# Convolution layers: norm products, pooling sums and squares moved between chunks; MLP: both products of a tile in turn for the first three tiles

**Profile.** One profiled execution on the slowest core, in us unless ns is written; L12 is line 12 of the kernel. 1 busy time (PEld: TensorE's weight loads), 2 busy tenths in 40 slices (PEclk: granted clock), 3 DMA queues, 4 the chain that ended last, 5 costly groups with the idle time before them and its releaser, 6 DMA issues.

```text
span 4414.6 us, 55518 instructions; the slowest of 8 cores (4386.6 to 4414.6 us)
## 1 busy us (share of the span) xinstructions
PE 3991.4 (90%) x21814; PEld 1751.8 (40%) x21814; DVE 2570.1 (58%) x3917; ACT 1763.4 (40%) x2498; POOL 505.4 (11%) x636
## 2 busy tenths in 40 slices
PE   4789998999998788999997989989999987899998
PEld 1333433444443333444443334334444333344443
DVE  2665556556563446666676646565656544566667
ACT  2478995111123242111245799821111333411113
POOL 2100003100012223000020000030000313310000
PEclk8899999999999899999999999999999999999999
DMA  8301101232412031232221000013242213011212
GB/s 206 71 1 29 29 10 19 48 67 48 88 29 51 22 72 27 58 72 46 56 66 37 1 1 1 10 29 67 48 88 50 48 26 84 10 29 29 34 24 96
DMA packets 62630, 202.05 MB, mean 46 GB/s; under 512 B 12576, under 2 KB 32352, under 8 KB 45216
## 3 DMA queue, kind: packets, MB, share of 16 engines
q0 software_dynamic: 28736, 163.09, 19.3%
q1 hardware_dynamic: 33632, 35.41, 2.8%
HBM read 298.72 MB, written 12.19 MB: 70 GB/s over the span
## 4 chain that ended last, share of the span: by engine, by line
PE 70%; DVE 9%; DMA 7%; ACT 6%; POOL 5%; issue 3%; SPq 1%; DVEq 0%; POOLq 0%; ACTq 0%
PE bank L187 70%; DMA ring<-wstream 4%; POOL arena L196 3%; DVE ft L193 2%; ACT ft L190 2%; DVE arena L193 2%; DVE x L199 2%; DVE ftp L193 1%; ACT pt L190 1%; ACT sq L190 1%; DMA x<-xT 1%; DVE arena L202 1%; POOL cv_rep L211 1%; SPq L211 1%; DMA cv_rep<-cv_u 1%
## 5 line engine op out<-in xcount | busy, mean ns | idle before, releaser
L187 PE MATMUL bank<-arena,ring 128*128 128x512 bf16 x11776 | 2674.2, 383 | 174.3 <-POOL arena L196 76.9
L187 PEld LDWEIGHTS bank<-arena,ring 128*128 128x128 bf16 x11776 | 1138.5, 98 | 1640.4 <-issue 161.8
L199 DVE SCALAR_TENSOR_TENSOR x<-bank,mod,x 128x512 f32<-128x512 f32 x1600 | 1176.1, 749 | 295.0 <-PE bank L187 209.2
L190 ACT ACTIVATE ft<-bank 128x512 f32<-128x512 f32 (+1 forms) x760 | 453.0, 596 | 1871.3 <-PE bank L187 1867.8
L193 DVE TENSOR_TENSOR arena<-ft 128x512 bf16<-128x512 f32 (+1 forms) x704 | 492.0, 699 | 791.8 <-ACT ft L190 788.9
L190 ACT ACTIVATE pt<-bank 128x1024 bf16<-128x1024 f32 x512 | 505.3, 1017 | 50.2 <-PE bank L187 44.8
L187 PE MATMUL bank<-arena 96*128 96x512 bf16 (+5 forms) x1760 | 426.5, 357 | 48.4 <-ACT pt L190 31.3
L211 POOL DMA_DIRECT2D ring<-wstream x130 | 69.7, 537 | 2815.3 <-PE bank L187 2727.5
L190 ACT ACTIVATE sq<-bank 128x1024 bf16<-128x1024 f32 (+2 forms) x286 | 278.6, 974 | 94.3 <-PE bank L187 94.0
L196 POOL TENSOR_SCALAR arena<-ft,der,mod 128x512 bf16<-128x512 f32 x240 | 245.3, 1032 | 511.3 <-DVE ft L193 511.3
L187 PE MATMUL bank<-pt,arena 128*128 128x512 bf16 (+5 forms) x1172 | 292.7, 360 | 4.6 <-DVE pt L193 2.4
(11 more groups left out here) (100 smaller groups left out, 1904.3 us busy)
## 6 DMA issues: line engine op xcount, KB each, us to landing
ring<-wstream POOLq DMA_DIRECT2D x130, 1024.0 KB, 10.1
x<-xT POOLq DMA_DIRECT2D x5, 2048.0 KB, 40.8
yT<-fin SPq DMA_DIRECT2D x40, 256.0 KB, 2.0
cv_rep<-cv_u SPq DMA_DIRECT2D x128, 67.5 KB, 2.1
cv_rep<-cv_u POOLq DMA_DIRECT2D x128, 67.5 KB, 2.2
arena<-arena SPq DMA_DIRECT2D x200, 32.0 KB, 1.9
cv_rep<-cv_u SPq DMA_DIRECT2D x32, 71.5 KB, 2.1
cv_rep<-cv_u POOLq DMA_DIRECT2D x32, 71.5 KB, 2.0
```

The costliest lines, as they stand in the source:

```text
L187: return self.hang(self.handle.matmul(out, lhsT=lhsT, rhs=rhs, start=start, stop=stop, skip_group_check=True))
L190: return self.hang(self.handle.activation(**kw)) if self.live else Blank()
L199: return self.hang(self.handle.scalar_tensor_tensor(**kw)) if self.live else Blank()
```

**Old kernel.**

| | us |
|---|---|
| device time, median of 3 runs | 4419.08 (4414.73 to 4419.35) |
| time of the profiled execution | 4415.65 |
| span of its slowest core, shown by the profile | 4414.6 |
| spans of the eight cores | 4386.6 to 4414.6 |
| TensorE matmuls busy | 3991.4 (90%) |
| VectorE busy | 2570.1 (58%) |
| ScalarE busy | 1763.4 (40%) |
| GpSimd busy | 505.4 (11%) |

**Task.**

```python
def rms_norm(x, g):
    xf = x.astype(jnp.float32)
    y = xf * lax.rsqrt(jnp.mean(xf * xf, axis=-1, keepdims=True) + EPS)
    return (y * g.astype(jnp.float32)).astype(x.dtype)
...
def conv_pool_mixer(h, w_in, w_dw, b_dw, ln_g, ln_b, w_grp, p_scale, w_out):
    a, gate, z = _split(h @ w_in, CONV_IN_SIZES)                     # 512 channels each
    u = a * jax.nn.sigmoid(gate)
    u = lax.conv_general_dilated(u, w_dw[:, None, :], ...) + b_dw    # depthwise, 31 taps
    u = jax.nn.silu(layer_norm(u, ln_g, ln_b))
    pz = multiscale_pool(z, w_grp, p_scale)                          # windows of 2, 4, 8, 16
    return jnp.concatenate([u, pz], axis=-1) @ w_out

def sq_relu_mlp(h, w1, w2):                                          # 1024 -> 4096 -> 1024
    return jnp.square(jax.nn.relu(h @ w1)) @ w2

def reference(...):
    for l in range(DEPTH):                                           # DEPTH = 4
        ...
        xs = xs + ms[2] * (attention if l % 2 == 0 else conv_pool_mixer)(modulate(rms_norm(xs, norm_g[l, 0]), ...))
        xs = xs + ms[5] * sq_relu_mlp(modulate(rms_norm(xs, norm_g[l, 1]), ms[3], ms[4]), mlp_w1[l], mlp_w2[l])
        ...                                                          # the same for the context tokens xp
```

**Patch.** In the MLP the first three tiles run as h0, o0, h1, o1, h2, o2, h3 (then h4, o3, h5, o4 as before). The norm of tile t+2 is begun beside tile t: its squares in the four slots of h(t), its sum at the last of them, its first four products (six at t = 2) between the pieces of o(t), and the others in h(t+1). In the convolution layer the squares of a coming tile are emitted ahead of an input product and their sums behind it; products and affine steps of a coming norm come in twos and threes, or one behind each output piece; the four pooling sums are spread over the four input chunks; the layer norm's VectorE part moves behind the third chunk; and in the last two tiles the pooling products are put between output pieces. The work is the same.

```diff
--- before.py
+++ after.py
@@ -778,8 +778,8 @@
                                 dve_scales(l_, 0)
                                 dve_scales(l_, 1)
 
-                blocks = [("h", 0)]
-                for k in range(len(seq)):
+                blocks = [(kind, k) for k in range(3) for kind in "ho"] + [("h", 3)]
+                for k in range(3, len(seq)):
                     if k + 1 < len(seq):
                         blocks.append(("h", k + 1))
                     blocks.append(("o", k))
@@ -809,14 +809,14 @@
 
                 def first_block(t):
 
-                    if t == 0:
-                        sq = norm_here(2)[0]
-                        return weave(4, *[(i, scales1[2 * i:2 * i + 2]) for i in range(4)], *[(i, [f]) for i in range(4) for f in sq[2 * i:2 * i + 2]])
-                    _, total, scales = parts[t + 1]
-                    tracks = [(0, [total]), (1, scales)]
-                    if t + 2 < NT:
-                        tracks.append((3, norm_here(t + 2)[0]))
-                    return weave(12, *tracks)
+                    early = (6, 7, 8, 9, 10, 11) if t == 2 else (6, 8, 10, 11)
+                    left = scales1 if t == 0 else parts[t + 1][2][6 if t == 3 else 4:]
+                    tracks = [(i * 4 // len(left), [f]) for i, f in enumerate(left)]
+                    if t < 3:
+                        sq, total, scales = norm_here(t + 2)
+                        tracks += [(i, [f]) for i in range(4) for f in sq[2 * i:2 * i + 2]]
+                        tracks += [(3, [total])] + [(s, [f]) for s, f in zip(early, scales)]
+                    return weave(12 if t < 3 else 4, *tracks)
 
                 n_next = {0: 2, 1: 1, 2: 2, 3: NT}[l]
                 begin = 4 if l == 1 else 1
@@ -1797,15 +1797,11 @@
                     rstd_use[0] = s_xr.at(m, 7)
                     ps.emptied(s_rstd.at("ln", "n", m), "norm", m)
 
-                def dve_scale(t):
-                    for k in range(8):
+                def scale(t, ks):
+                    for k in ks:
                         dve_nproduct(hm[t], t, k, rstd)
-
-                def pool_affine(t):
-                    if t >= 2:
-
-                        pool.wait_ge(*ps.ready("cz", l, 0 if t == 2 else t - 1, 3))
-                    for k in range(8):
+                        if k == 0:
+                            pool.wait_ge(*ps.ready("cz", l, 0 if t == 2 else t - 1, 3))
                         pool_naffine(hm[t], l, 0, t, hbufs[t], k)
 
 
@@ -2061,16 +2057,20 @@
                         pe_outproj(t, j)
                         dve_resid(l, 0, j, t, ("co", l, t, j))
 
-                def stats(t, ks):
+                def squares(t, ks):
                     for k in ks:
                         act_nsquare(hm[t], t, k)
+
+                def sums(t, ks):
+                    for k in ks:
                         pe_nstat(hm[t], 7, k)
 
-                def stat_all(t):
-                    stats(t, range(8))
-
-                def project(t, c):
+                def project(t, c, ahead=None, ks=()):
+                    if ahead is not None:
+                        squares(ahead, ks)
                     pe_in(t, c)
+                    if ahead is not None:
+                        sums(ahead, ks)
                     act_in(t, c)
                     dve_in(t, c)
                     if c % 2 == 1 and t >= 2:
@@ -2080,53 +2080,59 @@
                 for t in range(2, NT):
                     hm[t] = norm_id()
                 for c in range(4):
-                    project(0, c)
-                    stats(2, (2 * c, 2 * c + 1))
+                    project(0, c, 2, (2 * c, 2 * c + 1))
                 replicate(sp, 0, 0)
                 replicate(pool, 0, 1)
                 act_nrstd(2, rstd_free())
                 project(1, 0)
-                dve_scale(2)
-                project(1, 1)
-                pool_affine(2)
-                stats(3, range(0, 4))
-                project(1, 2)
-                stats(3, range(4, 8))
-                project(1, 3)
+                scale(2, range(0, 3))
+                project(1, 1, 3, (0, 1))
+                scale(2, range(3, 6))
+                project(1, 2, 3, (2, 3))
+                scale(2, range(6, 8))
+                project(1, 3, 3, (4, 5))
+                squares(3, (6, 7))
+                sums(3, (6, 7))
                 for t in range(3):
+                    coming = t + 3 < NT
 
                     pe_taps(t)
                     act_mean_in(t)
-                    for gi in range(4):
-                        dve_pool(t, gi)
+                    dve_pool(t, 0)
                     project(t + 2, 0)
+                    dve_pool(t, 1)
                     pe_mean(t)
                     act_var_in(t)
                     pe_pool(t, 0)
                     act_pool(t, 0)
                     project(t + 2, 1)
+                    dve_pool(t, 2)
                     pe_var(t)
                     act_ln_rstd(t)
-                    if t + 3 < NT:
+                    if coming:
                         act_nrstd(t + 3, rstd_free())
-                    dve_ln(t)
                     pe_pool(t, 1)
                     act_pool(t, 1)
                     project(t + 2, 2)
+                    dve_ln(t)
                     act_silu(t)
+                    dve_pool(t, 3)
                     pe_pool(t, 2)
                     act_pool(t, 2)
                     project(t + 2, 3)
                     pe_pool(t, 3)
                     act_pool(t, 3)
-                    if t + 3 < NT:
-                        dve_scale(t + 3)
-                        pool_affine(t + 3)
                     if t < 2:
-                        outproj(t, range(4))
-                        if t + 4 < NT:
-                            stat_all(t + 4)
-                        outproj(t, range(4, 8))
+                        if coming:
+                            scale(t + 3, (0, 1))
+                        for j in range(8):
+                            if t + 4 < NT and j < 4:
+                                squares(t + 4, (2 * j, 2 * j + 1))
+                            outproj(t, (j,))
+                            if t + 4 < NT and j < 4:
+                                sums(t + 4, (2 * j, 2 * j + 1))
+                            if coming and j < 6:
+                                scale(t + 3, (j + 2,))
                     else:
                         for s_ in (sa, sg, sz):
                             ring_done(s_, ps.ready("cz", l, NT - 1, 3))
@@ -2137,17 +2143,24 @@
                 act_mean_in(3)
                 for gi in range(4):
                     dve_pool(3, gi)
-                outproj(2, (4, 5))
+                outproj(2, (4,))
+                pe_pool(3, 0)
+                act_pool(3, 0)
+                outproj(2, (5,))
                 pe_mean(3)
                 act_var_in(3)
-                outproj(2, (6, 7))
+                pe_pool(3, 1)
+                act_pool(3, 1)
+                outproj(2, (6,))
+                pe_pool(3, 2)
+                act_pool(3, 2)
+                outproj(2, (7,))
+                pe_pool(3, 3)
+                act_pool(3, 3)
                 pe_var(3)
                 act_ln_rstd(3)
                 dve_ln(3)
                 act_silu(3)
-                for gi in range(4):
-                    pe_pool(3, gi)
-                    act_pool(3, gi)
 
                 hm2 = {t: norm_id() for t in range(2)}
                 tapped = [ps.ready("cv", l, NT - 1, 3)]
@@ -2167,19 +2180,22 @@
                 for j in range(2, 4):
                     outproj(3, (j,))
                     dve_pool(4, j)
-                outproj(3, (4,))
+                pe_pool(4, 0)
+                act_pool(4, 0)
                 pe_var(4)
                 act_ln_rstd(4)
                 total0()
-                dve_ln(4)
-                act_silu(4)
-                for gi in range(4):
-                    pe_pool(4, gi)
-                    act_pool(4, gi)
                 beside = scales0
-                for j in range(5, 8):
+                for j in range(4, 7):
                     outproj(3, (j,))
+                    pe_pool(4, j - 3)
+                    act_pool(4, j - 3)
+                    if j == 4:
+                        dve_ln(4)
+                        act_silu(4)
                     beside.pop(0)()
+                outproj(3, (7,))
+                beside.pop(0)()
                 for j in range(8):
                     outproj(4, (j,))
                     if beside:
```

**Predicted.** TensorE was taken as the bound, idling behind the norms. Four MLPs at 15 us (60) plus 32 us in the convolution layers made 92 us less, about 4327, shaded to 4332 us, range 4288 to 4376.

**After the run.** The edit saved 3.2% of the run time.

The kernel after takes 4273.2 us (median; 4271.4 to 4278.13) against 4419.1 us, a ratio of 0.9675 (95% interval 0.9656 to 0.9694): 146 us less. Medians are of the fast executions alone, since in some executions one die or both run at a lower granted clock and the time is 2 to 15% longer. The profiled execution took 4271.4 us, the span of its slowest core is 4270.3 us.

The account below looks back on a forecast made before the run.

Parts of the forecast that it names:

- the sum for a convolution layer: Convolution layer: squares 7, residual adds 12, gated chunks 3, late pooling sum minus 6, leaving 16 us a layer, 32 in all.
- The MLP term: Four MLPs: o0 fills the 8.39 us wait, affine steps come a block early; 15 us each, 60 us.
- The step that allowed 1 us before each of three output blocks: MLP: each out block waits for its last hidden piece through ScalarE and VectorE; 1 us, three times.
- One reading: Layer 2's first MLP group: matmuls run at a lower clock after each gap, eight taking 3.57 instead of 1.89 us.
- That VectorE would keep up: MLP: VectorE has 13.04 us of work a tile against about 16.5 of TensorE, so should keep up.
- The term of the residual adds: Convolution layer: 24.9 us on adds, mostly from eight norm products queued ahead; spread out, half back, 12 us.
- The term of the squares: Convolution layer: squares awaited between input chunks cost 8.6 us; sums behind the chunk should not wait, 7 us gained.
- The two small terms: Convolution layer: 3 of 9.4 us gained on gated chunks; 6 us lost to the late last pooling sum over three tiles.
- The strongest rival: VectorE's list: waiting products stall out blocks, the late pooling sum stalls chunks; about 4440 us; slower by over 0.2% given 0.04.

**Why the forecast fell short: right in the MLP, half the size in the convolution layers.**

**The main cause.** The kernel became 146 us faster because TensorE stopped waiting behind work that other engines' in-order lists put ahead of what it needed. With the MLP part alone the time fell by 66 us; with the norm products of the convolution layers put back ahead of the output pieces 38 us came back, and with the squares put back behind the input products about 20 us. These three make some 125 of the 146 us, between 120 and 130 by the way they are counted. The remainder was not tested by itself. The traces put 7 us of it at the squares between the output pieces of the first tile (with the products put back, the stretch from its taps to the next is still 67.2 and 66.8 us in the two layers, where it was 71.2 and 70.1) and 3 us at the ends of the convolution layers; the rest is not assigned.

**The step that failed** is the sum for a convolution layer: 16 us a layer were forecast, 32 in all, and the traces show 39 and 36 us, 75 in all. Its two largest terms were too small, and two small ones had an effect on the waits but none on the time.

**The MLP term, forecast at 60 us, was right.** The step was: o0 fills the 8.39 us behind h0, the affine steps of a tile are made a block early, four times 15 us. Measured from the start of h0 to that of h4: 76 us before, 59.4 to 61.3 us after, 62 us in all. The step that allowed 1 us before each of three output blocks was about right in sum (4.0 us) and wrong in place. Eight sum matmuls (2.28 us) stand between each hidden block and its output block; they cover the last squared piece at o1 and o2. At o0 they do not, and 1.54 us are left: VectorE makes all eight products of tile 1 beside h0, two between one squared piece and the next, most after a wait of 0.5 to 0.6 us for GpSimd, and later only one between two. The other 2.49 us stand ahead of h4, which now follows h3 without an output block between. With only the order of blocks changed 34 us were gained and a tile took 18.4 us instead of 15.9, so about half of the term hangs on the earlier start of the norms. One reading was too strong: the clock was not lower after each gap, as behind the third one, of 2.13 us, eight matmuls took 1.89 us.

**That VectorE would keep up was right.** It is busy for 13.86 us in a tile of 15.90 us; the 1.54 us in o0 are the one place of this part where it is late.

**The term of the residual adds, forecast at 12 us a layer, was mis-sized.** The step halved a wait of 24.9 us, TensorE's for the adds that free its banks, for no reason that a row gave. Of that, 21.7 us were two waits (11.03 and 10.68 us), each because eight products, held up by GpSimd's sixteen transfer issues of 8.55 us, stood ahead of the adds. With two products ahead and one behind each output piece they became 0.59 and 4.01 us, so 17 us of this wait went, not 12. Undoing this alone cost 38 us (36 by the ratios), 18 to 19 a layer; the 1 to 2 us beyond the wait are matmuls at the lower clock.

**The term of the squares, forecast at 7 us a layer, was mis-sized.** The waits, 8.6 us, went down to 0.8 us as forecast. But they cost more than the list said, at a granted clock of 1.00: the second of two sums waited 0.3 us more for its own square, and each listed wait began 0.16 us late, so that a chunk of 24 products and two sums took 7.37 us from start to start where 5.62 are enough, 1.75 us for a listed 1.27. Left out was also that some cores had taken 58 or 60 us for the stretch up to the first taps where the others took 57, so that the median was 58. All cores now take 46.2 us: 11 to 12 us a layer, and 11 us a layer came back when it was undone. The same move between the output pieces of the first tile, where eight squares had been waited for one after the other, was not in the sum; by the traces it gives 3 to 4 us a layer.

**Adding up the list of waits left out the clock and the ends of the waits.** In the MLP elapsed time had been compared with the count of matmuls at full pace, which holds all of it. In the convolution layers only the list was added up. In the first of them 29.0 us of waits went but 37.6 us of time. About half of the difference is waits listed too short or not at all, and the other half, 4.4 us, the clock: eight matmuls behind a wait of 11.03 us had taken 3.38 us to the next piece instead of 1.73, twenty-four behind one of 3.07 us 6.84 instead of 5.19, and the granted clock between the first two taps rose from 0.88 to 0.97. The Trainium skill, in "TensorE: Matmul & The Clock Gate", section "Wait — 56ns, not 53.3ns?", puts a matmul of 512 columns at 426.7 ns at 1.2 GHz and at 215.7 ns at 2.4 GHz; the trace agrees, with 3.38 us for eight (422 ns) at a granted clock of 0.50, and 62.32 us for 288 (216 ns) at 1.00.

**The two small terms came out as zero.** They were, a layer, 3 us gained on TensorE's wait for the gate product and 6 us lost because the last pooling sum now stands behind the layer norm on VectorE. Both effects exist. The wait for the gate product fell from 9.4 to 0.7 us in a layer, and new waits of about 1 to 1.5 us appeared at the fourth chunk. But with the layer norm moved back, or with sums and layer norm moved back, the time was 0.9671 and 0.9674 of before, against 0.9675: other waits take up the difference. With both moved back the waits of a layer add up to 30.4 us, against 30.2. The length of the layers says the same within 1 us with both moved back, and within 4 us with the layer norm alone. So the forecast took 6 us a layer off for a loss that was paid by what it replaced.

**The strongest rival, products ahead of the adds that free banks, at 4440 us, did not come.** In the convolution layers the change takes away exactly this. In the MLP products and adds alternate, and a product waits 0.5 to 0.6 us for its buffer, less than the 0.86 us of an output piece. The mechanism exists: what is left of the long waits, 4.01 us in the second tile with 32 matmuls of 9.70 instead of 7.08 us behind it, is adds behind a product that waits 6.99 us for GpSimd. The nearest case is the run with all eight products ahead of the adds: 4311.5 us.

**What to carry to other kernels.**

Where an in-order list holds a group of instructions that wait for a third engine, put what frees the busiest engine's buffers between them, one for one: the same products, adds and transfers took 38 us less. To size such a change, start from the elapsed time of the stretch minus its matmuls at full pace, not from the sum of the listed waits, and take off what will still be waited for; and take a named wait as gained only when what stands next behind it is earlier too. Removing the 9.4 us for the gate product gained nothing that the runs can show.

**What the runs showed of the hardware.**

- VectorE did not take a ready add past a waiting product: in the kernel before, banks of output pieces that TensorE had filled by 1432.5 us were read from 1442.70 us on, behind six products that waited for GpSimd. The Trainium skill says the same in "TensorE: Matmul & The Clock Gate", section "Architectural detail: the array is 16× 32×32, not 1× 128×128": "ACT/DVE are strict FIFO". The trace agrees.
- A gap does not always cost clock. In the kernel before, gaps of 2.13 us in one MLP were followed by eight matmuls in 2.53 us in one tile (granted clock 0.69 from 2912 to 2917 us) and in 1.89 us in the next (1.00 from 2932 to 2936 us); with the order of blocks alone changed, gaps of 1.78 us every 18.4 us in layer 0 left the granted clock at 1.00.
- Two sum matmuls behind a wait took 0.91 instead of 0.59 us in a stretch whose granted clock was 1.00. They were not slower themselves (0.39 us each, 0.38 without the wait): the second started 0.52 us after the first, and ScalarE's two squares were 0.52 us apart.
- Issuing transfers takes time of GpSimd's own list: sixteen replication transfers held it for 8.55 us, 0.53 us each, and its affine steps began only behind them.
